# Neighbourhood attention taken by pairs of heads, with queries stored without zeros

### What is the reference?

```python
def neighbourhood_attention(q, k, v, k_ctx, v_ctx, rpb):
    # ... row and column windows of the 8 x 64 grid; bias = -inf outside them
    scale = NA_HEAD_DIM ** -0.5
    s_loc = jnp.einsum("brqhd,brkhd->bhrqk", qg, kg).astype(jnp.float32) * scale + bias[None]
    s_ctx = jnp.einsum("brqhd,bchd->bhrqc", qg, k_ctx).astype(jnp.float32) * scale
    p = jax.nn.softmax(jnp.concatenate([s_loc, s_ctx], axis=-1), axis=-1).astype(v.dtype)
    o = (jnp.einsum("bhrqk,brkhd->brqhd", p[..., :n_loc], vg)
         + jnp.einsum("bhrqc,bchd->brqhd", p[..., n_loc:], v_ctx))
    return o.reshape(b, l, D_NA)
```

### What was edited?

The second attention gets loops of its own, which take 16 pairs of heads and tiles. The queries are stored as Q2, with both heads of a pair in one chunk; each head's scores are a product over its own 64 partitions. The products of the two heads are issued in turn, for the scores and for the values. A pair has two score banks of four; the transposes lag the scores by two pairs and the values by three. One reciprocal serves both heads of a pair. PT2 has four buffers where it had three.

```diff
-        QZ = sb("QZ", [P, 8 * S], over=scratch + 12 * 1024)
+        Q2 = sb("Q2", [P, 4 * S], over=scratch + 12 * 1024)
...
-        PT2 = sb("PT2", [P, 3 * S], over=where["RPB"])
+        PT2 = sb("PT2", [P, 4 * S], over=where["RPB"])
...
-            pool.memset(QZ[:, :], 0.0).then_inc(zeros_ready, 1)
...
         TensorE:
+            def attend_pairs(scores, values, meanwhile):
+                n0, pairs = TT * H, TT * H // 2
+                for p in range(pairs + 3):
+                    if p < pairs:
+                        if p >= 2:
+                            pe.wait_ge(exp_done, n0 + 2 * p - 2)
+                        scores(p).then_inc(score_done, 1)
+                    meanwhile(p)
+                    if 0 <= p - 2 < pairs:
+                        m = p - 2
+                        pe.wait_ge(prob_ready, n0 + m + 1)
+                        if m >= 1:
+                            pe.wait_ge(pt_ready, n0 + 2 * m)
+                        for i in range(2):
+                            for k in range(4):
+                                at = (m % 2 * 2 + i) * S + k * P
+                                mm = pe.transpose(bank[4 + i][:, k * P:(k + 1) * P], PROB2[:, at:at + P], IDENT[:, :])
+                            mm.then_inc(prob_turned, 1)
+                    if p >= 3:
+                        m = p - 3
+                        c, j = m // TT, m % TT
+                        pe.wait_ge(pt_ready, n0 + 2 * m + 2)
+                        if c >= 2 and j == 0:
+                            pe.wait_ge(olo_ready, H // 2 + c - 1)
+                        for k in range(4):
+                            for i in range(2):
+                                at = (m % 2 * 2 + i) * S + k * P
+                                mm = pe.matmul(bank[6 + c % 2][DH * i:DH * i + DH, j * P:(j + 1) * P], values(2 * c + i, j, k),
+                                               PT2[:, at:at + P], start=k == 0, stop=k == 3)
+                        mm.then_inc(pv_done, 1)
...
-                    q = QZ[:, h * S + j * P:h * S + (j + 1) * P]
-                    near = KT2[:, c * KEYS:c * KEYS + S].rearrange("p (r c) -> p r c", r=ROWS)[:, :, NEAR[j]:NEAR[j] + KW]
-                    pe.matmul(dst[:, 0:CTX], q, near, start=True, stop=True)
-                    return pe.matmul(dst[:, CTX:], q, KT2[:, c * KEYS + S:(c + 1) * KEYS], start=True, stop=True)
+                    for part in range(2):
+                        for i in range(2):
+                            head = slice(DH * i, DH * i + DH)
+                            if part:
+                                key = KT2[head, c * KEYS + S:(c + 1) * KEYS]
+                            else:
+                                key = KT2[head, c * KEYS:c * KEYS + S].rearrange("p (r c) -> p r c", r=ROWS)[:, :, NEAR[j]:NEAR[j] + KW]
+                            mm = pe.matmul(bank[p % 2 * 2 + i][:, part * CTX:(part + 1) * CTX],
+                                           Q2[head, c * S + j * P:c * S + (j + 1) * P], key, start=True, stop=True)
+                    return mm
...
         ScalarE:
+                for p in range(pairs + 4):
+                    if 0 <= p - 2 < pairs:
+                        m = p - 2
+                        if m >= 2:
+                            act.wait_ge(pv_done, n0 + m - 1)
+                        for i in range(2):
+                            act.wait_ge(prob_turned, n0 + 2 * m + i + 1)
+                            act.activation(chunk(PT2, m % 2 * 2 + i), bank[4 + i][:, :], ACT.Copy).then_inc(pt_ready, 1)
+                    if p < pairs:
+                        for i in range(2):
+                            act.wait_ge(neg_ready, n0 + 2 * p + i + 1)
+                            act.activation(chunk(PROB2, p % 2 * 2 + i), bank[p % 2 * 2 + i][:, :], ACT.Exp,
+                                           bias=soft_pair(p, 0)[:, i:i + 1], accum_out=soft_pair(p, 1)[:, i:i + 1]).then_inc(exp_done, 1)
...
-                            for i in range(2):
-                                rows = slice(DH * i, DH * i + DH)
-                                ins = act.activation(
-                                    by_tiles(chunk(QZ, 2 * c + i)[rows, :]), by_rows(src[rows, :]), ACT.Copy, scale=DH ** -0.5)
+                            ins = act.activation(by_tiles(chunk(Q2, c)), by_rows(src[:, :]), ACT.Copy, scale=DH ** -0.5)
...
         VectorE:
+                for p in range(pairs + 4):
+                    if p < pairs:
+                        dve.wait_ge(score_done, n0 + p + 1)
+                        for i in range(2):
+                            biased(p, i, bank[p % 2 * 2 + i]).then_inc(dve_seq, 1)
+                            seq.add()
+                        for i in range(2):
+                            dve.wait_ge(dve_seq, seq.add(0) - 1 + i)
+                            dve.tensor_reduce(soft_pair(p, 0)[:, i:i + 1], bank[p % 2 * 2 + i][:, :], AX.X, ALU.max,
+                                              negate=True).then_inc(neg_ready, 1)
+                    if 0 <= p - 1 < pairs:
+                        m = p - 1
+                        dve.wait_ge(exp_done, n0 + 2 * m + 2)
+                        after(dve.reciprocal(soft_pair(m, 2), soft_pair(m, 1)))
+                        for i in range(2):
+                            prob = chunk(PROB2, m % 2 * 2 + i)
+                            ins = dve.tensor_scalar(prob, prob, soft_pair(m, 2)[:, i:i + 1], None, ALU.mult)
+                        ins.then_inc(prob_ready, 1)
```

More of the change, by code:

```diff
@@ L232, in block_pair_kernel @@
         UC = sb("UC", [P, TT * S], over=where["SQ"])
-        PT2 = sb("PT2", [P, 3 * S], over=where["RPB"])
+        PT2 = sb("PT2", [P, 4 * S], over=where["RPB"])
+        assert where["PT2"] + 4 * S * 4 <= where["H_LO"] + KC * S * 4
         PROB2 = sb("PROB2", [P, 4 * S], over=where["SQ"])
@@ L325, in block_pair_kernel @@
         table_in = sem("table_in")
-        zeros_ready = sem("zeros_ready")
         sig_ready = sem("sig_ready")
@@ L364, in soft, with soft_pair @@
             return STAT[:, 128 + n % 4 * 3 + i:128 + n % 4 * 3 + i + 1]
+        def soft_pair(p, i):
+            return STAT[:, 160 + p % 2 * 6 + 2 * i:160 + p % 2 * 6 + 2 * i + 2]
         def by_rows(t):
@@ L626, in _ @@
             sum_squares(0)
-            for norms in range(1, 4):
-                sum_squares(norms)
-            pool.wait_ge(stat_ready, 4)
-            pool.memset(QZ[:, :], 0.0).then_inc(zeros_ready, 1)
-            for norms in range(4, 6):
+            for norms in range(1, 6):
                 sum_squares(norms)
@@ L780, in attend @@
                 pe.wait_ge(olo_ready, (n0 // TT + H) // 2)
+            def attend_pairs(scores, values, meanwhile):
[28 more added lines that the diff above has]
+                        mm.then_inc(pv_done, 1)
+                pe.wait_ge(exp_done, n0 + TT * H)
+                keep_warm(8, 0)
+                pe.wait_ge(olo_ready, H)
             def mixer1():
@@ L956, in make_outputs @@
                 def make_outputs(step):
-                    if step == 3:
+                    if step == 1:
                         pe.wait_ge(act_ready, 2)
@@ L966, in make_outputs, with scores, values @@
                         pe.wait_ge(mixed, 6)
-                    if step == 5:
+                    if step == 3:
                         pe.wait_ge(mixed, 8)
[L970 to L973, removed]
+                def scores(p):
+                    c, j = p // TT, p % TT
+                    if p == 0:
                         pe.wait_ge(ft_dve, 1)
-                    if n == 2:
+                    if p == 1:
                         pe.wait_ge(bias_ready, H)
-                    q = QZ[:, h * S + j * P:h * S + (j + 1) * P]
-                    near = KT2[:, c * KEYS:c * KEYS + S].rearrange("p (r c) -> p r c", r=ROWS)[:, :, NEAR[j]:NEAR[j] + KW]
-                    pe.matmul(dst[:, 0:CTX], q, near, start=True, stop=True)
-                    return pe.matmul(dst[:, CTX:], q, KT2[:, c * KEYS + S:(c + 1) * KEYS], start=True, stop=True)
-                def values(n, k):
-                    h, j = n // TT, n % TT
+                    for part in range(2):
[8 more added lines that the diff above has]
+                    return mm
+                def values(h, j, k):
                     if k < 2:
@@ L986, in values @@
                     return VC[:, ((k - 2) * H + h) * DH:((k - 2) * H + h + 1) * DH]
-                attend(TT * H, scores, lambda n: 4, PROB2, PT2, values, make_outputs)
+                attend_pairs(scores, values, make_outputs)
                 strips(U_OUT2, KC, A_HI, A_LO)
@@ L1151, in attend, with attend_pairs @@
                         output(c, bank[6 + c % 2][:, :]).then_inc(ohi_ready, 1)
+            def attend_pairs(output, meanwhile):
+                n0, pairs = TT * H, TT * H // 2
+                for p in range(pairs + 4):
[11 more added lines that the diff above has]
```

(28 more changed lines are left out.)

### Where does the old version spend its time?

One profiled execution on the slowest core, in us unless ns is written; L12 is line 12 of the kernel. 1 busy time (PEld: TensorE's weight loads), 2 busy tenths in 40 slices (PEclk: granted clock), 3 DMA queues, 4 the chain that ended last, 5 costly groups with the idle time before them and its releaser, 6 DMA issues.

```text
span 1801.8 us, 23671 instructions
## 1 busy us (share of the span) xinstructions
PE 1766.1 (98%) x8305; PEld 1438.0 (80%) x8305; DVE 1120.8 (62%) x1952; ACT 650.3 (36%) x939; POOL 79.9 (4%) x64
## 2 busy tenths in 40 slices
PE   5999999999999999999999999999999999999998
PEld 3888888888878778887888888988678888888887
DVE  6777678655746655469969953579575363434343
ACT  3542222233255553244222343433354342323232
POOL 2000000020000000200000001200000200000002
PEclk8999999999999999999999999999999999999999
DMA  8766566334223202536656532453300233333331
GB/s 272 234 209 221 160 208 198 114 98 118 75 71 104 59 1 70 171 108 212 203 170 197 166 99 87 117 180 94 59 1 13 82 94 94 94 105 93 93 94 47
DMA packets 361486, 219.98 MB, mean 122 GB/s; under 512 B 11576, under 2 KB 358724, under 8 KB 361412
## 3 DMA queue, kind: packets, MB, share of 16 engines
q1 hardware_dynamic: 361412, 219.03, 40.8%
HBM read 216.91 MB, written 2.11 MB: 122 GB/s over the span
## 4 chain that ended last, share of the span: by engine, by line
PE 94%; DVE 3%; DMA 1%; issue 1%; SPq 1%; ACT 1%; DVEq 0%; ACTq 0%
PE bank L647 26%; PE bank L649 26%; PE bank L648 26%; PE bank L774 3%; PE bank L677 2%; PE bank L678 2%; PE bank L681 1%; PE bank L764 1%; PE bank L832 1%; PE bank L979 1%; DVE GACC L1409 1%; PE bank L980 1%; PE bank L929 1%; PE bank L699 1%; PE bank L809 1%
## 5 line engine op out<-in xcount | busy, mean ns | idle before, releaser
L647 PE MATMUL bank<-H_HI,W_HI 128*128 128x512 f32 x1304 | 508.4, 390 | 1.4 <-DVE W_LO L1385 1.3
L648 PE MATMUL bank<-H_LO,W_HI 128*128 128x512 f32 x1304 | 507.4, 389 | 0.0
L649 PE MATMUL bank<-H_HI,W_LO 128*128 128x512 f32 x1304 | 507.4, 389 | 0.0
L1077 ACT ACTIVATE W_HI<-RAW 128x1024 fp32r<-128x1024 f32 x279 | 293.4, 1055 | 478.9 <-PE bank L649 456.0
L1385 DVE TENSOR_TENSOR W_LO<-RAW,W_HI 128x1024 fp32r<-128x1024 f32 x282 | 345.7, 1226 | 86.5 <-ACT W_HI L1077 76.9
L647 PEld LDWEIGHTS bank<-H_HI,W_HI 128*128 128x128 f32 x1304 | 244.1, 187 | 54.3 <-issue 2.9
L647 PE MATMUL bank<-A_HI,W_HI 128*128 128x512 f32 x736 | 287.0, 390 | 0.0
L649 PE MATMUL bank<-A_HI,W_LO 128*128 128x512 f32 x736 | 286.4, 389 | 0.0
L648 PE MATMUL bank<-A_LO,W_HI 128*128 128x512 f32 x736 | 286.4, 389 | 0.0
L649 PEld LDWEIGHTS bank<-H_HI,W_LO 128*128 128x128 f32 x1304 | 244.1, 187 | 51.5
L648 PEld LDWEIGHTS bank<-H_LO,W_HI 128*128 128x128 f32 x1304 | 244.1, 187 | 51.4 <-issue 0.2
(11 more groups left out here) (266 smaller groups left out, 1679.6 us busy)
## 6 DMA issues: line engine op xcount, KB each, us to landing
RAW<-in_ffn_w SPq DMA_DIRECT2D x120, 512.0 KB, 4.8
GBUF<-in_w_ada SPq DMA_DIRECT2D x33, 1024.0 KB, 6.9
RAW<-in_mlp_w SPq DMA_DIRECT2D x64, 512.0 KB, 3.8
RAW<-in_w_in SPq DMA_DIRECT2D x57, 512.0 KB, 3.8
GBUF<-in_ada_w SPq DMA_DIRECT2D x24, 1024.0 KB, 7.0
RAW<-in_w_out SPq DMA_DIRECT2D x16, 512.0 KB, 3.5
RAW<-in_ffn_w SPq DMA_DIRECT2D x16, 384.0 KB, 3.0
RAW<-in_w_branch SPq DMA_DIRECT2D x8, 512.0 KB, 3.6
```

The lines of the kernel that those rows point to most:

```text
L647: pe.matmul(dst, w_hi, x_hi, start=first and i == 0, stop=False)
L648: pe.matmul(dst, w_hi, x_lo, start=False, stop=False)
L649: mm = pe.matmul(dst, w_lo, x_hi, start=False, stop=last and i == len(blocks) - 1)
L1077: act.activation(strip_of(W_HI, slot), strip_of(RAW, slot), ACT.Copy).then_inc(hi_ready, 1)
```

### How long did it take before?

| what | before |
|---|---|
| time, median of 3 runs | 1803.83 us (1803.43 to 1803.91) |
| the profiled execution: its own time | 1803.62 us |
| the profiled execution: its span | 1801.8 us |
| PE busy | 1766.1 us, 98% of the span |
| DVE busy | 1120.8 us, 62% |
| ACT busy | 650.3 us, 36% |
| mean granted TensorE clock | 0.996 |

### What did the forecast say?

TensorE bounds the second attention at 5.04 us a pair; overlap makes the step about 3.6 us, so 14 steps save 20 us, less about 2 us at the pipeline's end: net 18 us, 1785.5 us, between 1780 and 1797.

### Did it help?

Change in run time: -1.4%.

| what | before | after |
|---|---|---|
| time, median | 1803.87 us (1803.43 to 1806.02) | 1779.36 us (1778.81 to 1779.87) |
| ratio, 95% interval | | 0.9859 [0.9847, 0.9872] |
| the profiled execution: its span | 1801.8 us | 1777.1 us |
| PE busy | 1766.1 us | 1738.8 us |
| DVE busy | 1120.8 us | 1110.1 us |

The change took 24.5 us off. The last row is read from the timelines: the stage shrank from 89.25 to 64.90 us, by 24.35 us, so the whole gain is in the second attention.

The account below looks back on a forecast made before the run.

Parts of the forecast that it names:

- seams: Second attention's score and value products: half-steps overlap only there, eight score records in five steps, sixteen value records in nine.
- changing halves: TensorE's step in the second attention: about 0.25 us a pair, part of the forecast 3.6 us.
- 14 steps: Second attention's pairs after the first two, which pass beside the branch outputs: each saves 1.43 us, 20 us together.
- the coarser pipeline: End of the second attention: the last pair is handled in larger pieces, which gives about 2 us back.
- TensorE was the bound: Second attention before the change: the chain of waits runs through TensorE without a gap, 5.04 us a pair.
- VectorE became nearly as tight: VectorE's work on a pair in the second attention: 3.37 us, about 3.45 with gaps, against TensorE's 3.6.
- Clearing the zeros: Zeros in the stored queries: clearing them was off the path, with no gain counted for it.
- no overlap at all: Rival for the second attention: halves do not overlap, a pair still costs 5.04 us, 1805.5 us; same 0.09, slower 0.06.

### Why was the prediction wrong?

The direction and the mechanism were right and the size was not: I forecast 1785.5 us within 1780 to 1797, and the kernel took 1779.36 us, just outside.

**The main cause.** The kernel became 24.5 us faster mainly because fp32 products of two heads that lie in different halves of the array run at the same time. A step fell from 5.03 to 3.10 us. Of these 1.93 us the overlap is 1.73: a pair's eight score records take four turns of 0.22 us, its sixteen value records eight turns of 0.11 us. With the pairs kept but every chance of overlap taken away (128-row scores with zeros, and the two heads' values kept apart by transposes) the kernel took 1803.96 us, a ratio of 0.9998 [0.9988, 1.0007] to the kernel before. With the two heads' values side by side again it took 1787.89 us, 16 us less; about 12 of these are the overlap of column halves and about 4 are two changes of kind fewer (0.30 of the 1.17 us by which the step fell). With the scores in row halves too it took 1779.36 us, another 8.5 us: 0.86 us of overlap a step, less the 0.15 us by which the transposes behind them became dearer.

**The smaller cause.** The other 0.20 us of a step, about 3 us of the kernel, come from fewer changes between products over the whole array, in row halves and in column halves: each change costs 0.15 to 0.20 us in the traces, and a pair has three where two units had four. This is worked out from the chains of waits; no run has the pairs in the changed kernel's order without overlap. By the rows its step would be 1.92 + 0.87 + 1.89 = 4.68 us, an estimate, and the kernel about 5 us faster than before.

**The step that failed.** I said that two neighbours would overlap only at their seams, because an fp32 product is two records in the same half: eight score records in five steps, sixteen value records in nine, with 0.25 us for changing halves, 3.6 us a pair. The runs show a full doubling, four turns and eight: values 2.04 to 1.02 us, scores 2.12 to 1.06 us, 3.1 us a pair. TensorE does not stay at the head of its queue: with all of a head's value products issued before the other head's, the second head's first record started four records early, and the values cost 1.51 us instead of the 1.9 of no overlap. Seams within two records are well inside that reach. The seams were 0.37 of the 0.5 us a pair that I had too much; the rest is the 0.25 us for changing halves, where the transposes became 0.15 us dearer. Over 14 steps that is 7 us.

**What was given back.** I allowed 2 us for the coarser pipeline at its end. More is lost, and in the middle too. At 3.1 us a step, 14 steps save 27 us, and the first two pairs' scores, 2.00 us in place of 3.64 beside the branch outputs, save 1.6 more; 24.4 of these 28.6 us arrived. So about 4 us went. They are waits of TensorE. Before its first score it waits 0.88 us for a VectorE copy, where before the change it waited 0.32 us, ahead of the second unit's. In front of the transposes it waits 4.3 us: 1.15 us as the ordinary steps begin, 1.0 us in each of two steps in the middle, and 1.2 us at the last two pairs. In the middle the cause is VectorE, which has 0.27 us a step to spare and has to fit in a 0.69 us subtraction for the output after a wait of 0.64 us for ScalarE. This is read from the timeline; no run moved the subtraction.

**What I had right.** TensorE was the bound, so its saving counted. VectorE became nearly as tight: I said 3.37 us a pair from the rows before, and its busy time is 3.07, because two equal instructions in a row overlap a little. Clearing the zeros was off the path: the unit-by-unit kernel without it did not become faster. Where I put "no overlap at all" at 1805.5 us, the kernel without overlap took 1803.96, but with its values split, so in another order than the one I had in mind; in the order of the change the estimate above lies about 5 us lower.

**What I had not seen.** My 0.25 us for changing halves was a guess with no row behind it. There is such a price, 0.15 us each time the full-height transposes follow the half-height scores, and the kernel before already paid one at every change to and from its values. With the queries without zeros put alone into the kernel before, the price at the transposes is paid 29 times more and the kernel takes 1809.1 us, 0.25% slower. In pairs it is paid once a step, about 2 us, and is part of the 3.1 us step.

### What carries over to other kernels?

Count which half of the array each product uses: two streams of 64-row or 64-column products with work close together in the queue cost as much as one, in fp32 too, and a product that uses half of the array beside nothing costs as much as a full one. In these runs it was enough that they lay about four records apart; alternation mattered only where a head's run was longer than that (eight value records). Count also how often the kind of product changes, between the whole array, row halves and column halves: here each change cost 0.15 to 0.20 us, so products of one kind belong together. Don't cut a product to half height unless a partner for the other half is close, and expect the next engine to become the limit: here VectorE was about 0.27 us a step away, so a further cut on TensorE could bring no more than that.

### What did the runs show of the hardware that was not expected?

- TensorE starts matmuls out of the order of issue when they lie in the other half. With the values issued by head, the second head's first value record started at 1321.18 us together with the fifth of the first head's eight; eight value records a head then cost 1.51 us a pair, four score records a head 1.07 us, the same as issued in turn (1.06).
- A 64-row fp32 product takes as long as a 128-row one: the four score records of a unit took 1.06 us in both.
- Full-height transposes behind half-height scores cost 0.15 us more: four took 0.59 instead of 0.44 us, eight in pairs 1.02 instead of 0.87. Behind the values' column halves they cost the same 0.15 us more (four took 0.59 us), values behind transposes 0.15 us (1.02 a unit, against 0.87 behind other values), and full-height scores behind values 0.20 us (1.06 a unit, against 0.86 behind other scores). The Trainium skill (TensorEngine Tiling (Array Packing), "Key Properties") says that a change of tiling mode drains TensorE; these numbers agree with that.
- On VectorE two like instructions with no wait between them take less than twice one: 0.76 us for two biases and 1.28 us for two reductions in the changed kernel's timeline, against 0.430 and 0.691 us for one in the kernel before.
